# The inverse square roots of GpSimd, over as many columns as are read

### Which function is being tuned?

```python
def rmsnorm(x, g):
    xf = x.astype(jnp.float32)
    y = xf * lax.rsqrt(jnp.mean(xf * xf, -1, keepdims=True) + NORM_EPS)
    return (y * g.astype(jnp.float32)).astype(x.dtype)

def trunk_layer(...):
    z_lat = modulate(rmsnorm(x, p['pre_mix_g']), sh1, sc1) @ p['w_in']
    ...                                   # mla: rmsnorm of q_a and kv_a
    ...                                   # rwkv: kk / |kk| and a group norm, for each of 4 heads
    x = x + gt1 * rmsnorm(y, p['post_mix_g'])
    h = modulate(rmsnorm(x, p['pre_ffn_g']), sh2, sc2)
    f = moe_ffn(h.reshape(B * L, D), p).reshape(B, L, D)
    return x + gt2 * rmsnorm(f, p['post_ffn_g']), None
```

### What was edited?

Each call of `roots` names how many columns its reader reads: 2 for the first roots of layer 0 (NL is 2), 2 for the attention norms, 4 for the heads of RWKV (RH is 4), 16 or 8 for the group norm (four or two tiles times RH), and 1, the new default, everywhere else. The number and order of the calls stay.

```diff
-            def roots(n, cols=8):
+            def roots(n, cols=1):
                 for _ in range(n):
                     pool.wait_ge(root_in, seen(root_in))
                     nc.gpsimd.tensor_tensor(root[:, 0:cols], root[:, 0:cols], minus_half[:, 0:cols], ALU.pow).then_inc(root_out, 1)
 
             for l in range(DEPTH):
-                roots(NT if l else 2)
+                if l == 0:
+                    roots(2, NL)
+                else:
+                    roots(NT)
                 end_phase(pool, "pool")
                 nc.gpsimd.memset(rb["loraW"], 0.0).then_inc(rs["zero"], 1)
-                roots(NT)
+                roots(NT, 2)
...
                     if i == 0:
-                        roots(1)
+                        roots(1, RH)
...
                         if lv == 3 and i + 1 < NT:
-                            roots(1)
+                            roots(1, RH)
...
-                roots(1, 16)
+                roots(1, len(tiles_of(l)) * RH)
                 roots(len(tiles_of(l)))
```

### What did one profiled run look like?

One profiled execution on the slowest core, in us unless ns is written; L12 is line 12 of the kernel. 1 busy time (PEld: TensorE's weight loads), 2 busy tenths in 40 slices (PEclk: granted clock), 3 DMA queues, 4 the chain that ended last, 5 costly groups with the idle time before them and its releaser, 6 DMA issues.

```text
span 2447.6 us, 40983 instructions
## 1 busy us (share of the span) xinstructions
PE 2056.4 (84%) x15851; PEld 1162.1 (47%) x15851; DVE 794.2 (32%) x1651; ACT 384.9 (16%) x822; POOL 432.3 (18%) x601
## 2 busy tenths in 40 slices
PE   5998898788889898898996789788668999999992
PEld 1333476664555444444443356466444444444541
DVE  3212176645471111111112734465461111111114
ACT  0111332221201110111110013132101111111110
POOL 0000001111112222222221110111112322223221
PEclk8999898999879999999998899799879999999996
DMA  9676010003049999999996820100238999999983
GB/s 369 230 272 223 3 44 2 3 11 126 35 169 336 377 390 371 391 376 363 371 384 255 303 92 1 44 3 12 117 156 317 399 381 378 383 382 385 372 346 138
DMA packets 150220, 569.61 MB, mean 233 GB/s; under 512 B 26664, under 2 KB 36776, under 8 KB 116177
## 3 DMA queue, kind: packets, MB, share of 16 engines
q1 hardware_dynamic: 125520, 530.03, 56.8%
q0 software_dynamic: 24576, 37.82, 4.5%
HBM read 567.66 MB, written 46.22 MB: 251 GB/s over the span
## 4 chain that ended last, share of the span: by engine, by line
PE 53%; DMA 28%; DVE 9%; ACT 4%; issue 3%; SPq 2%; POOL 1%; POOLq 0%; DVEq 0%; ACTq 0%; PEldq 0%
DMA arena<-in_exp_w_up_dram 24%; PE pb L1358 11%; PE pb L875 7%; PE pb L1377 4%; PE pb L1361 3%; PE pb L854 3%; PE pb L1058 2%; PE pb L1278 2%; PE pb L812 1%; PE pb L909 1%; PE pb L943 1%; PE pb L1133 1%; PE pb L954 1%; PE pb L1011 1%; PE pb L912 1%
## 5 line engine op out<-in xcount | busy, mean ns | idle before, releaser
L1361 PE MATMUL pb<-arena 128*64 128x256 f32 x3072 | 353.8, 381 | 18.2 <-DMA arena<-in_exp_w_up_dram 17.6
L1358 PE MATMUL pb<-arena 128*128 128x512 f32 x512 | 262.2, 669 | 76.8 <-DMA arena<-in_exp_w_up_dram 70.7
L1361 PEld LDWEIGHTS pb<-arena 128*64 128x64 f32 x3072 | 215.5, 134 | 138.7 <-issue 41.3
L2289 DVE TENSOR_TENSOR arena<-arena,pb 128x128 f32<-128x128 f32 (+1 forms) x128 | 41.4, 323 | 668.8 <-ACT arena L1717 652.6
L854 PE MATMUL pb<-arena 128*128 128x128 f32 x1136 | 158.8, 285 | 63.9 <-DVE arena L1758 55.0
L1358 PEld LDWEIGHTS pb<-arena 128*128 128x128 f32 x512 | 106.8, 214 | 211.9 <-issue 210.6
L854 PEld LDWEIGHTS pb<-arena 128*128 128x128 f32 x1136 | 129.8, 144 | 126.5 <-issue 69.8
L875 PE MATMUL pb<-arena 128*128 128x464 f32 (+3 forms) x480 | 185.2, 544 | 3.4 <-ACT arena L1452 3.4
L1377 PE MATMUL pb<-arena 128*64 128x512 f32 x768 | 186.0, 604 | 1.6 <-DVE arena L2295 1.6
L1717 ACT ACTIVATE arena<-pb 128x128 f32<-128x128 f32 (+1 forms) x128 | 39.4, 308 | 931.8 <-PE pb L1361 466.7
L2334 POOL TENSOR_TENSOR arena<-arena 128x8 f32<-128x8 f32 (+1 forms) x42 | 71.5, 1701 | 576.5 <-DVE arena L1749 311.4
(11 more groups left out here) (300 smaller groups left out, 2687.3 us busy)
## 6 DMA issues: line engine op xcount, KB each, us to landing
arena<-in_exp_w_gate_dram SPq DMA_DIRECT2D x128, 1024.0 KB
arena<-in_exp_w_up_dram SPq DMA_DIRECT2D x128, 1024.0 KB
arena<-in_exp_w_down_dram SPq DMA_DIRECT2D x128, 1024.0 KB, 22.0
arena<-in_ada_w_dram SPq DMA_DIRECT2D x40, 1024.0 KB, 7.6
arena<-y_rows SPq DMA_DIRECT2D x36, 512.0 KB, 6.9
arena<-mod_rows SPq DMA_DIRECT2D x17, 512.0 KB, 6.9
arena<-in_ada_w_dram SPq DMA_DIRECT2D x4, 2048.0 KB, 15.0
arena<-in_w_in_dram SPq DMA_DIRECT2D x4, 1920.0 KB, 16.9
```

The lines of the kernel that those rows point to most:

```text
L1358: last = mm(pb[:, 2 + j % 2, :], gT[:, j % 2, k, :], ring_gu[:, j, :, k, :], start=(k == 0), stop=(k == KD - 1))
L1361: last = mm(pb[f * FEW:(f + 1) * FEW, 2 + j % 2, 0:FF], gT_few[:, j % 2, k, :], ring_gu[:, j, :, k, f * P:(f + 1) * P], start=(k == 0), st ...
```

### What were the times without the change?

| | before |
|---|---|
| median of three runs | 2445.25 us (2444.01 to 2449.5) |
| span of the profiled execution | 2447.6 us |
| TensorE busy (matmul) | 2056.4 us, 84% |
| VectorE busy | 794.2 us, 32% |
| GpSimd busy | 432.3 us, 18% |
| ScalarE busy | 384.9 us, 16% |
| mean granted TensorE clock | 0.917 |

### Did it help?

Change in run time: -0.6%.

| | before | after |
|---|---|---|
| median of six runs | 2447.38 us (2443.89 to 2450.41) | 2433.07 us (2426.59 to 2438.21) |
| ratio to before, 95% interval | | 0.994 (0.9922 to 0.9958) |
| span of the profiled execution | 2447.6 us | 2434.6 us |
| GpSimd busy | 432.3 us | 392.4 us |
| VectorE busy | 794.2 us | 792.7 us |

The kernel is faster by 14.3 us in the medians, by 10 to 19 us by the interval. GpSimd does 39.9 us less work, so about a third of what it saves reaches the end. One execution of a later run (the first with a delayed walk) took 5867.27 us where its other nine took 2440 to 2449; it counts as slow, and the ratio and median given there leave it out.

The account below looks back on a forecast made before the run. TensorE and weight transfers carry most of the chain, but VectorE waits for GpSimd's roots where the change acts. 8 x 1.10 + 3 x 0.95 + 1.26 = 12.9 us, counted as 11, gives 2434 us, between 2427 and 2444.

Parts of the forecast that it names:

- A root's price: GpSimd roots: 158 ns a column and 378 besides; 536, 694, 1010 ns over 1, 2, 4 columns if the line holds.
- The rival: Roots below 8 columns: no shrinking, as 8 are one unit; only 1.26 us remain, 2444 us; the same 0.24.
- The main cause: At the norms VectorE waits for nearly every root; 8 chain pieces going to 1 column give 8 x 1.10 us.
- Most of the saving is off the path: The 42 roots shrink by about 40 us in all; the chain pieces give 12.9 us.
- The RWKV roots: In the mixer's stage the chain runs through TensorE; no root of the RWKV preparation ends a long wait.
- The count of pieces: Chain of waits: 13 pieces of the roots' line, 8 going to 1 column, 3 to 2, one 16 to 8, one unchanged.
- The term 8 x 1.10: Chain of waits: 8 roots going to 1 column, 1.10 us each, part of the 12.9 us sum.
- What other work takes back: Nearly as late pieces of TensorE or a transfer take some back: 11 us counted of 12.9.
- An earlier start of a walk: Experts' weight loads begin after their layer's roots, so an earlier start is carried through the walk.
- The way to the slower side: Earlier transfers meet in a worse order and TensorE's granted clock drops in a walk: about 2453 us; slower 0.06.

Follow-up runs that it names:

- the first with a delayed walk: Changed kernel with two unread 13-column powers before each of eight roots after the first layer's output projection; ratio 0.9979 to before, median 2444.59 us.

### Why was the prediction right, and which of its terms were off?

The forecast was 2434 us, 11 less than before, and 2433.07 were measured, 14.3 less than before. Point by point:

**A root's price is a straight line in its columns.** The forecast took 378 ns plus 158 ns a column from the shapes of 8 and 16 and carried it down to one. The changed kernel's roots took 545 ns over one column, 699 over two, 1008 over four, where 536, 694 and 1010 were forecast. The rival, that 8 columns are one unit of work, is out.

**The main cause is the one-column roots of the norms.** The forecast was that VectorE writes a mean square there, waits for GpSimd and goes on, so that a shorter root shortens the path. With only those 22 roots shortened the kernel was 8.3 us faster (interval 4.7 to 11.7), with only the others shortened 3.9 us (0.7 to 7.1). With every root lengthened to 16 columns it was 16.9 us slower (13.7 to 20.3). The roots move the time both ways, by about what they cost on the chain of waits: 9.9, 4.1 and 15 us in that order.

**Most of the saving is off the path, as forecast.** GpSimd worked 39.9 us less. Four stretches show what the one-column roots gave, each compared between one trace before and one after: from the group norm of the first layer to the first weight transfer 117.8 to 115.95 us, over the norms that open the second layer 97.7 to 95.7, from the norm ahead of the second layer's experts to their weight transfers 51.7 to 48.9, from the first of the two roots that close the kernel to the end 26.1 to 23.9. That is 1.9 + 2.0 + 2.8 + 2.2 = 8.9 us; 9 roots of 1.10 would give 9.9. The other 13 are on no piece of the chain of the kernel before.

**The RWKV roots gave nothing that shows, as forecast, though the first pair of traces looked otherwise.** From the first RWKV root of the second layer to its group norm the trace was 5.9 us shorter after the change, 195.54 to 189.62. But with those roots back at 8 columns the stretch took 189.67 us, as long as in the changed kernel and at the same granted clock of 0.92. In five traces of kernels with these roots at 4 columns it took 184.17 to 191.49 us, and the same stretch of the first layer took 208.57 us before and 209.65 after. So the length doesn't follow the roots at 4 and 8 columns, and the 195.54 us is most likely scatter between executions; 5.0 of the 5.9 us are longer TensorE time on the same matmuls. The granted clock has a part in it (0.90 there, 0.92 to 0.96 in the runs of 190 us and less), but not the whole, as the run of 191.49 us had 0.89. With the roots at 16 columns the stretch took 189.63 us at 0.95, but two of the four then stood on the chain, and the changed kernel took 187.40 at the same clock: there they may cost something.

**The count of pieces was one short.** The forecast found 8 one-column roots on the chain; it is 9. The very last root of the kernel is on the path too, but the chain of waits shows it as a step of GpSimd's queue and not under the line of the roots; that step fell from 1.69 to 0.60 us. The term 8 x 1.10 should have been 9 x 1.10.

**What other work takes back was a guess, and no run sizes it.** The forecast took 12.9 us from its pieces and kept 11, as nearly critical matmuls or transfers would take 2 back. With the ninth root the sum is 14.0 us. The measured 14.3 (10 to 19 by the interval) leaves room for none and for a give-back of 2. The four stretches above show about 1, and two of the nine roots, behind the first layer's output projection, are no longer on the chain of the kernel after. That the median lies within 1 us of the forecast is partly luck: the saving was 14.3 us and not 11, and the kernel before came out at 2447.38 us in six runs, where the forecast had started from the 2445.25 of three.

**An earlier start of a walk is carried through.** The forecast counted on an earlier start of the walk over the experts to reach the end in full. With spare powers that pushed the first walk's start back by 50.7 us the kernel took 47.5 to 49.7 us longer and the walk still 659.7; with 13.8 us, 8.4 longer in the medians, the walk 659.8. A walk that takes 659 to 664 us in every trace, wherever it starts, passes on what happens ahead of it, and what lies behind it kept its length too. Both runs made the start later; whether a few microseconds of a shift are lost can't be told at this scatter.

**The way to the slower side** was a drop of the granted clock in a walk, which would have ended at about 2453 us. No such drop came: the granted clock was 0.93 before and 0.92 after in the first walk, 0.94 both times in the second, and 0.917 and 0.918 over the whole. The two walks took 659.3 and 608.9 us before, 662.5 and 610.3 after, and 660.0 and 609.7 in a second trace of the changed kernel.

### What carries over to other kernels?

A small operation between two engines that wait for each other counts with its whole length, however little of the span it fills: 9 roots of 545 ns instead of 1641 make up 9.9 of the 14.0 us on the chain here, though GpSimd was busy for only 18% of the span. Price it from two shapes of the same trace, count the pieces on the chain of waits (the queue's steps too, not only the instruction's line) and compare stretches between fixed events of the two traces. A difference in one stretch of a single pair of traces is no evidence before a second trace of the same program shows how much that stretch scatters.

### What did the runs show of the hardware?

A power on GpSimd costs by the column of 128 partitions: 545 ns for one, 699 for two, 1008 for four, 1640 for 8, 2431 for 13, 2903 for 16, all within 10 ns of 378 + 158 a column. A product of two operands on the same engine took 1276 ns over 512 columns, 2.5 ns a column with everything in it, so a power's column costs some sixty times as much as a product's.

The Trainium skill, on the page "GPSIMD Engine Reference" in the section "Performance versus the Vector engine", puts the addition of two tensors at about 2.6 cycles an element of a core at 1.2 GHz; by that page an estimate is 2.2 ns a column. The product in this trace, at 2.5 ns with its fixed part in it, is near that; the power, at 158 ns, is another price class and has to be read from a trace.

TensorE's granted clock differs between executions of one program. In the RWKV stretch of the second layer the changed kernel ran at 0.92 in one trace and at 0.95 in another, and the stretch took 189.62 and 187.40 us. In the first tile of that stretch four matmuls (L1023) took 3.32 us in the trace before, at a granted clock of 0.58, and 1.93 in the trace after, at 1.00. In the trace before the clock was still 1.00 one microsecond into the stretch and then 0.50, the lower level of 1.2 GHz, over the 3.4 us ahead of these matmuls; TensorE had been busy without a pause since the stretch began, in both traces. What brought the clock down no run here shows.
